# A layer norm's channel sums moved to GpSimd, one product in place of four

## What was changed

GpSimd, idle between its last square sum and the output projection, adds the four tiles of `y_c` into one (first the tiles in pairs, 128 x 256, then the two results, 128 x 128), and then the four tiles of `csq` the same way. Each of the two sums over channels is then one product and not four. The variance's product stands behind unit cz 0 and not in front of it. The buffer `csum` lies where `csq` lies.

```diff
+    csum = at("csum", U0, [P, N_C // 2, OWN])
...
+        def sum_tiles(src, dst, done):
+            eng.tensor_tensor(dst[:, 0:2, :], src[:, 0:2, :], src[:, 2:4, :], ALU.add).then_inc(done, 1)
+            eng.wait_ge(done, 1)
+            eng.tensor_tensor(dst[:, 0, :], dst[:, 0, :], dst[:, 1, :], ALU.add).then_inc(done, 1)
+
+        eng.wait_ge(cconv_done, N_C)
+        sum_tiles(y_c, csum, csum_done)
+        eng.wait_ge(csq_done, 1)
+        sum_tiles(csq, csq, csqs_done)
         split_until(0, OUT0 + 6)
...
         def c_mean():
-            eng.wait_ge(cconv_done, N_C)
+            eng.wait_ge(csum_done, 2)
             eng.wait_ge(y_read, N_B - 3)
-            for i in range(N_C):
-                last = mm(ps[:, bY, 0:P], ones_c[:], y_c[:, i, :], start=(i == 0), stop=(i == N_C - 1))
-            last.then_inc(cmean_done, 1)
+            mm(ps[:, bY, 0:P], ones_c[:], csum[:, 0, :], start=True, stop=True).then_inc(cmean_done, 1)
         def c_var():
-            eng.wait_ge(csq_done, 1)
-            for i in range(N_C):
-                last = mm(ps[:, bY, 0:P], ones_c[:], csq[:, i, :], start=(i == 0), stop=(i == N_C - 1))
-            last.then_inc(cvar_done, 1)
+            eng.wait_ge(csqs_done, 2)
+            mm(ps[:, bY, 0:P], ones_c[:], csq[:, 0, :], start=True, stop=True).then_inc(cvar_done, 1)
...
             add_state(n - 1, 1)
-            if n == N_B - 2:
-                c_var()
             for i, t in enumerate(GROUP[n]):
                 if t[0] in HALO:
                     halo_tile(t)
                 else:
                     unit(*t)
+                if n == N_B - 2 and i == 0:
+                    c_var()
                 if i == (1 if t[0] in HALO else 3):
                     own_y(n - 1)
```

More of the change, by code:

```diff
@@ L222, in hybrid_mixer_kernel @@
         sem, ("cconv_done", "cmean_done", "cmid_done", "csq_done", "cvar_done", "csd_done", "cnorm_done", "csilu_done"))
+    csum_done, csqs_done = map(sem, ("csum_done", "csqs_done"))
     yz_done, ysq_done, ysq_summed, bms_done, bsd_done, rb_done = map(
```

## What the kernel has to compute

```python
def layernorm(x, g, b):
    mu = jnp.mean(xf, axis=-1, keepdims=True)
    var = jnp.mean(jnp.square(xf - mu), axis=-1, keepdims=True)
    y = (xf - mu) * lax.rsqrt(var + LN_EPS)
    return (y * g + b)
...
u = c_a * jax.nn.sigmoid(c_g)
u = causal_dwconv(u, conf_conv_w, conf_conv_b)      # 31 taps, 512 channels
u = layernorm(u, conf_ln_g, conf_ln_b)
y_c = jax.nn.silu(u) * jax.nn.silu(c_z)
```

## The kernel as it stood

| | |
|---|---|
| median time | 267.61 us |
| profiled execution: time, span of its slowest core | 267.46 us, 265.7 us |
| busy share TensorE, VectorE, ScalarE, GpSimd | 96%, 83%, 51%, 8% |
| TensorE busy, 185 to 220 us; granted clock | 35.00 of 35.00 us; 1.00 |
| TensorE waiting for another engine, 170 to 240 us | 0.2 us in one wait, for w_lo, in front of an output product |
| VectorE busy, 200 to 205, 205 to 210, 210 to 220 us | 3.91, 4.20, 5.34 us |
| GpSimd busy, 160 to 220 us | 0.00 us |
| DMA share, 210 to 220 and 220 to 240 us | 0.02 and 0.91 |

### Its profile

How to read it: one execution, slowest core, us unless ns; L and a number is a source line. 1 busy time by engine, 2 the same in 40 slices (tenths; PEclk the granted TensorE clock), 3 DMA queues, 4 the chain that set the end, 5 groups by cost and what they waited for, 6 DMA issues and landing times.

```text
span 265.7 us, 4378 instructions; the slowest of 8 cores (264.5 to 265.7 us)
## 1 busy us (share of the span) xinstructions
PE 253.8 (96%) x1685; PEld 234.6 (88%) x1685; DVE 220.8 (83%) x449; ACT 134.7 (51%) x200; POOL 22.3 (8%) x30
## 2 busy tenths in 40 slices
PE   6599899999999999999999999999999999999991
PEld 6479688999999999999999988998997998887881
DVE  1597976998899977898598899979987849989983
ACT  2696462772697540301213345144386267678943
POOL 3034340000000000000000000000000000012603
PEclk9799999999999999999999999999999999999997
DMA  5999623305520571254067048038115507999932
GB/s 79 327 332 329 240 84 100 137 2 158 168 71 1 158 185 54 52 190 158 0 176 221 1 114 247 36 88 263 47 33 164 200 5 173 297 306 323 297 108 79
DMA packets 11508, 39.87 MB, mean 150 GB/s; under 512 B 1248, under 2 KB 1504, under 8 KB 11488
## 3 DMA queue, kind: packets, MB, share of 16 engines
q1 hardware_dynamic: 11488, 39.60, 48.7%
HBM read 39.07 MB, written 0.52 MB: 149 GB/s over the span
## 4 chain that ended last, share of the span: by engine, by line
PE 75%; DVE 16%; DMA 3%; ACT 3%; issue 1%; SPq 1%; DVEq 0%
PE ps L714 13%; PE ps L686 12%; PE ps L685 11%; PE ps L684 11%; PE ps L880 5%; DVE w_lo L1043 4%; PE ps L728 4%; PE ps L729 3%; PE ps L730 3%; DVE h_lo L1051 3%; DMA x_in<-x_chunk 3%; PE ps L866 3%; DVE x_in L1061 2%; ACT x_in L442 2%; DVE x_in L1058 2%
## 5 line engine op out<-in xcount | busy, mean ns | idle before, releaser
L684 PE MATMUL ps<-h_hi,w_hi 128*128 128x346 f32 (+4 forms) x240 | 80.3, 334 | 0.1
L686 PE MATMUL ps<-h_hi,w_lo 128*128 128x346 f32 (+4 forms) x240 | 77.7, 324 | 0.0
L685 PE MATMUL ps<-h_lo,w_hi 128*128 128x346 f32 (+4 forms) x240 | 77.6, 324 | 0.0
L1043 DVE TENSOR_TENSOR w_lo<-w_raw,w_hi 128x1024 fp32r<-128x1024 f32 x42 | 50.8, 1231 | 4.3 <-ACT w_hi L425 4.3
L684 PEld LDWEIGHTS ps<-h_hi,w_hi 128*128 128x128 f32 x240 | 45.7, 191 | 1.9 <-issue 1.2
L685 PEld LDWEIGHTS ps<-h_lo,w_hi 128*128 128x128 f32 x240 | 45.8, 191 | 0.3
L686 PEld LDWEIGHTS ps<-h_hi,w_lo 128*128 128x128 f32 x240 | 45.7, 190 | 0.4
L425 ACT ACTIVATE w_hi<-w_raw 128x1024 fp32r<-128x1024 f32 x42 | 41.9, 1046 | 0.2 <-DMA w_raw<-w_tiles 0.2
L499 ACT ACTIVATE xs<-xr,prm 128x694 f32<-128x694 f32 (+1 forms) x16 | 13.1, 820 | 54.4 <-DVE xr L1083 54.4
L714 PE MATMUL ps<-h_own,w_raw 128*128 128x130 f32 (+2 forms) x288 | 37.3, 285 | 0.0
L714 PEld LDWEIGHTS ps<-h_own,w_raw 128*128 128x128 f32 x288 | 35.8, 190 | 0.0
(11 more groups left out here) (180 smaller groups left out, 350.2 us busy)
## 6 DMA issues: line engine op xcount, KB each, us to landing
w_raw<-w_tiles SPq DMA_DIRECT2D x60, 512.0 KB, 5.0
x_in<-x_chunk SPq DMA_DIRECT2D x2, 940.0 KB, 14.2
x_in<-x_chunk SPq DMA_DIRECT2D x2, 684.0 KB, 9.9
w_raw<-w_tiles SPq DMA_DIRECT2D x4, 256.0 KB, 8.1
more_raw<-w_tiles SPq DMA_DIRECT2D x2, 512.0 KB, 7.9
x_in<-x_chunk SPq DMA_DIRECT2D x2, 456.0 KB, 8.0
pg<-post_g SPq DMA_DIRECT2D x1, 512.0 KB, 8.6
x_tm<-x_own SPq DMA_DIRECT2D x1, 512.0 KB, 9.5
```

The lines of the kernel that those rows point to most:

```text
L684: mm(dst, hi, h_hi[:, k, a:a + w], start=(k == 0), stop=False)
L685: mm(dst, hi, h_lo[:, k, a:a + w], start=False, stop=False)
L686: last = mm(dst, lo, h_hi[:, k, a:a + w], start=False, stop=(k == KD - 1))
L1043: eng.tensor_tensor(halves("lo", s), halves("raw", s), halves("hi", s).bitcast(F32), ALU.subtract).then_inc(wlo_dve, 1)
```

## On the chip

The edit saved 0.56% of the run time.

| | before | after |
|---|---|---|
| median time, 6 runs each | 267.77 us (267.36 to 268.81) | 266.30 us (266.15 to 266.80) |
| ratio of the times | | 0.9944, 95% interval 0.9924 to 0.9964 |
| profiled execution: time, span of its slowest core | 267.46 us, 265.7 us (core 1) | 266.80 us, 265.1 us (core 7) |

What follows compares the result with a forecast made beforehand. The prediction took TensorE to bound the kernel where the change acts: two sums giving back 0.67 us each, 1.34 us, less 0.1 us of waiting, gain 1.24 us, giving 266.4 us, range 265.9 to 267.2.

Steps and rivals of the forecast that it cites:

- the prices of GpSimd's adds: GpSimd's adds take 1.04 us (128x256) and on average 1.58 us (128x128), a pair about 2.7 us with the wait between.
- The main cause: Each channel sum on TensorE takes one 0.22 us product instead of four in 0.89 us: 0.67 us each, together 1.34 us.
- TensorE sets the pace there: From 185 to 220 us TensorE is busy without a gap at full clock, and both sums lie on its chain.
- the gain reaches the end: Later rounds and weight loads follow TensorE, so the gain reaches the end nearly whole: 1.34 less 0.1, or 1.24 us.
- GpSimd's sums are hidden: Mean's adds: 2.7 us within 3.5 us; squares' sum ready at about 199.2 us, TensorE through unit cz 0 at about 199.1 us.
- The 0.1 us that the forecast kept back for a wait: TensorE's wait for the sum of squares behind unit cz 0: near zero, at most some tenths, put at 0.1 us.
- the later square root costs nothing: Square root and ScalarE's next work come at about the old time, so nothing of that comes back to TensorE.
- the slack that it was argued from: VectorE has 1.41 us of slack before it finishes the y of this round.
- The way to the slower side: Doubled add prices or slowed VectorE: TensorE waits over 0.7 us at both products, about 268.6 us; slower by over 0.3%: 0.07.

## Review

### Why the prediction was right

The forecast was 266.4 us, 1.2 us under a median of 267.61 us, and the kernel took 266.30 us, 1.47 us under a median of 267.77 us. That the number came within 0.1 us is in part chance: the change measured again gained 1.0 us (0.6 to 1.3). The span of a core, averaged over the eight cores and the timed executions, wanders less and fell by 1.31 us. The mechanism was right; the prices of GpSimd's adds were not, and there the forecast had luck, as told below.

**The main cause.** Six float32 products of 128x128 by 128x128 left TensorE's queue in a stretch where TensorE never waits. Round 6, from its first transposes to those of round 7, took 22.8 us before and 21.44 us after on all eight cores: 1.35 us for six products, 0.22 us each. The dose in both directions bears it out. With the mean's sum alone on GpSimd (three products gone) the stretch took 22.11 us and the kernel was 0.62 us faster; with each of the two products written nine times (sixteen more) the stretch took 25.01 us, 3.57 us more, or 0.22 us each.

**That TensorE sets the pace there** was read from its busy time, 35.00 of 35.00 us at a granted clock of 1.00, and from a single wait of 0.2 us between 170 and 240 us. It was right. In the Trainium skill, "SBUF — State Buffer", section "SBUF: two separate sides", TensorE's reads of SBUF never wait for another engine's port, and this trace agrees as far as it goes: the step from product to product in unit cz 0 is 0.23 us while GpSimd adds beside it, and was 0.23 us in the kernel before.

**That the gain reaches the end.** From round 7's first transposes to the end the cores took 56.6 us on average before, and 56.7 and 56.5 us in two executions of the change. VectorE leads in the output projection, but it starts that stretch on TensorE's word, with the same 0.8 us wait for the transposes (L866 before, L878 after) in both kernels, so it starts as much earlier. In the 56.7 us two cores stand out with 57.4 us: there ScalarE waited 3.0 and 3.3 us for a weight tile's transfer, and VectorE stood 0.9 and 0.5 us for ScalarE in front of the last w_lo. The second execution of the change shows no such core.

**That GpSimd's sums are hidden.** They were, but otherwise than reckoned. A pair of adds was priced at 2.7 us both times, from adds of the same shapes elsewhere in the kernel (1.04 and 1.58 us). The mean's pair took 2.25 + 0.46 us with 0.08 us between, 2.8 us, and was done 0.36 us before the product's weights were loaded. The squares' pair took 0.73 + 0.89 us, 1.7 us, and was done 0.32 us before. So the total was right for one pair, with both of its terms wrong, and 1 us too high for the other. The 0.1 us that the forecast kept back for a wait was not needed: the saving in round 6 is 1.35 us, not 1.24.

Here two errors cancelled. The forecast let the product of the squares start as soon as the sum was there. In the kernel with this product in front of unit cz 0, 0.53 us passed from the ready sum (199.32 us) to the product's end (199.85 us), where the product takes 0.22 us in the stream. Had the squares' pair taken the reckoned 2.7 us from the end of the squares (197.32 us), the product would have ended at about 200.55 us and not at 200.03 us. By this estimate some 0.5 us would have been lost, where the forecast had 0.1 us.

**That the variance's product should stand behind unit cz 0** was taken as given by the change and proved to be what holds the gain. With the product back in front of the unit, TensorE waited 0.71 us for GpSimd and lost 0.27 us more in starting again; the stretch took 22.42 us and the kernel was only 0.2 us faster (between 0.6 us faster and 0.2 us slower). By itself the place is worth nothing: with the move alone, on the old four products, the ratio was 0.9995 (0.9986 to 1.0004) and the stretch 22.79 us.

**That the later square root costs nothing** was right: after the start of the round it came at 12.85 us, and at 12.81 us before. But the slack that it was argued from is gone. VectorE waited 1.41 us for TensorE's product of this round's y before, and now starts on it the moment its taps for the x tile (L1106) are done:

```profile
202.37 2.64 DVE L1106 SCALAR_TENSOR_TENSOR xs<-xr,prm,xs 128x1040 f32<-128x1040 f32 x2
205.04 0.29 DVE L1308 TENSOR_TENSOR ytmp<-ps,ea 128x128 f32<-128x128 f32 x1
```

The product comes 1.35 us sooner after the start of the round, and the taps come no sooner, since they hang on ScalarE, which hangs on the square root. This is the timeline of the changed kernel; no idle time stands in front of the second line. After a further gain of TensorE in this round VectorE's taps would end behind TensorE's product. Whether TensorE would then wait was not tested: VectorE still waits 2.43 us for TensorE once in round 7, in both kernels.

**The way to the slower side** was adds at twice their price, or a VectorE slowed by them, so that TensorE waits at both products. The first add did take twice its price, 2.25 us for 1.04 us, and there was room for it, as the second add of the pair took 0.46 us for 1.58 us. GpSimd's adds alone, with TensorE's products left as they were, cost nothing (ratio 1.0000, 0.9990 to 1.0010).

What stays open: with each of the two products written nine times the time rose by 3.06 us (2.65 to 3.43) against the kernel before, where round 6 rose by 2.2 us and the mean span of a core by 2.18 us. The rest is in no core's span, and what it is was not found.

### What to carry to other kernels

A reduction over partitions by a product with a constant matrix costs one product for each tile; where a slack engine can add the tiles first, all but one go, and each product removed from a gapless TensorE stretch gives back its step in the chain (0.22 us here, for its two instructions), not their own durations (0.27 us each). The adds put two more hand-overs into the dependency, so let the bound engine have independent work before the product: here one unit of 1.4 us was worth three quarters of the gain. To judge a change of 0.5%, compare the same stretch on each core, which repeats to 0.05 us where the time of one kernel ranges over a microsecond and more, and average the spans of all cores.

### What the runs showed of the hardware

One GpSimd operation had two prices. The add of 128x256 float32 took 2.25 to 2.26 us for the mean and 0.73 us for the squares, on all eight cores. VectorE's timeline beside the long one, in the changed kernel:

```profile
188.49 0.68 DVE L1471 TENSOR_TENSOR g_tok<-g_tok,g_tok 128x512 f32<-128x512 f32 x1
189.10 1.21 DVE L1051 TENSOR_TENSOR w_lo<-w_raw,w_hi 128x1024 fp32r<-128x1024 f32 x1
190.23 0.51 DVE L1091 TENSOR_TENSOR xr<-ps,rbc 128x348 f32<-128x348 f32 x1
190.66 0.68 DVE L1295 TENSOR_TENSOR xdd<-ps,dt_dec 114x512 f32<-114x512 f32 x1
```

The add ran from 188.65 to 190.90 us. Up to 190.31 us VectorE read two SBUF tensors; then it read one from PSUM and one from SBUF, and the add was done 0.6 us later. The short one, 197.40 to 198.13 us, fell almost wholly beside VectorE operations with one input from PSUM (197.46 to 198.18 us). It goes both ways: the add of 128x128 that follows (198.21 to 199.10 us) took 0.89 us and not 0.46 us beside VectorE's y_lo, and the w_lo after it took longer too:

```profile
198.09 0.68 DVE L1449 TENSOR_TENSOR y_lo<-y_a,y_hi 128x512 fp32r<-128x512 f32 x1
198.69 1.48 DVE L1051 TENSOR_TENSOR w_lo<-w_raw,w_hi 128x1024 fp32r<-128x1024 f32 x1
```

This w_lo took 1.48 us on all eight cores and 1.22 us before. With GpSimd's adds in place but TensorE's four products kept for each sum, TensorE is 0.67 us later there and VectorE with it, so the add is done (198.01 us) before y_lo and w_lo begin (198.13 and 198.73 us): it takes 0.46 us and w_lo 1.22 us, on all cores. The gain of one engine has moved another into this collision. It costs TensorE nothing: its only wait between 180 and 240 us is 0.2 us in front of an output product, as before the change.

The Trainium skill, "SBUF — State Buffer", section "SBUF: two separate sides", says that VectorE with two SBUF inputs and a GpSimd operation that reads SBUF contend for a pair of ports, which one of them holds for a whole instruction while the other is blocked. The order of these times agrees; no run varied VectorE's operations alone, so the ports are the likely cause and not a shown one. In the Trainium skill, "GPSIMD Engine Reference", section "Instruction dispatch", about 2.5 cycles an element is the floor for an operation of two inputs, which is 2.1 ns by the 1.2 GHz of the same page (an estimate). The trace agrees: the undisturbed adds here, 0.73 us for 256 elements of a partition and 0.46 us for 128, differ by 0.27 us for 128 elements, 2.1 ns each.
